# A hybrid S5 and retention block on 8 cores: the input and output products and the scan move from GpSimd to VectorE, the sums of squares and all state evictions to ScalarE, the shifted lags to GpSimd's DMA queue

### Which function is being tuned?

```python
h = rms_norm(x, norm_pre)
u_s, z_s, q, k, v, z_r, gl_s, gl_r = jnp.split(h @ w_in, SPLIT_IDX, axis=-1)
y_s = s5_mixer(u_s, ...) * jax.nn.silu(z_s)
y_r = retention(q, k, v) * jax.nn.silu(z_r)
m = jax.nn.sigmoid(gl_s) * (y_s @ w_proj_s5) + jax.nn.sigmoid(gl_r) * (y_r @ w_proj_ret)
x = x + rms_norm(m @ w_out, norm_post)

# s5_mixer: 64 groups of 16 inputs, 64 complex states each
bu_re = jnp.einsum('blgh,gph->blgp', uf, bb_re)
bu_im = jnp.einsum('blgh,gph->blgp', uf, bb_im)
_, _, xr, xi = lax.associative_scan(combine, (a_re, a_im, bu_re, bu_im), axis=1)
y = einsum('blgp,ghp->blgh', xr, c_re) - einsum('blgp,ghp->blgh', xi, c_im) + d_skip * uf
g = jax.nn.gelu(y)
out = g * jax.nn.sigmoid(g @ w_glu + b_glu)
```

### What was edited?

VectorE makes the input products and the output products in whole 128x1024 operations, one part every one or two window steps, and runs the scan in 16 parts at the m steps. ScalarE squares and sums rows of x, for which 16 more tiles of 512 KB are streamed in the first 17 window steps; its sums go to a root, a reciprocal, a diagonal matrix and one matmul per half. ScalarE evicts both halves of every state. The products' turns begin earlier, the key rotations are spread over more steps, the first S5 outputs come one v step later, and GpSimd's own queue loads the shifted lags right after each clearing.

```diff
+    def rows_for_norms(n):
+
+        if 1 <= n <= 16:
+            i = (n - 1) % 8
+            entries.append(("s", 4 * (i // 2) + 2 * ((n - 1) // 8) + i % 2, 2, len(steps) - 1))
...
-NORM_AT = {window_at(7): 0, window_at(31): 1}
+NORM_AT = {window_at(15): 0, window_at(30): 1}
+ROOT_AT = {window_at(10): 0, window_at(19): 1}
 SIGNS_AT = window_at(15)
 SCALE_AT = window_at(18)
-TURN_AT = {window_at(n): j for j, n in enumerate((26, 27, 28, 29, 30, 33, 34, 35))}
+WINDOW_AT = {window_at(n): j for j, n in enumerate((19, 21, 23, 25, 27, 29, 30, 32))}
+M3_AT = {window_at(n): j for j, n in enumerate((33, 34, 35, 36, 37, 38, 39, 40))}
+TURN_AT = {window_at(n): j for j, n in enumerate((21, 23, 26, 28, 29, 31, 33, 34))}
...
-K_AT = {**{window_at(n): (b,) for b, n in enumerate((8, 9, 11, 12))}, T_W: (4, 5, 6), T_W + 2: (7,)}
+K_AT = {**{window_at(n): (b,) for b, n in enumerate((11, 12, 13, 14))}, T_W: (4, 5), T_W + 1: (6,), T_M + 1: (7,)}
 K_HEAD_AT = {T_W + 1: (0, 1, 2, 3, 4, 5), T_W + 2: (6,)}
-K_REST_AT = {T_W + 1: (0, 1, 2, 3), T_W + 3: (4, 5, 6)}
+K_REST_AT = {T_W + 2: (0, 1), T_W + 4: (2, 3), T_M: (4,), T_M + 2: (5, 6)}
+SCAN_AT = {nth("m", n): parts for n, parts in ((3, (0,)), (4, (1,)), (5, (2,)), (6, (3,)), (7, (4,)), (8, (5,)), (9, (6,)), (10, (7,)),
+                                               (11, (8, 9)), (12, (10, 11)), (13, (12, 13)), (14, (14,)), (15, (15,)))}
 QK_TURN_AT = T_OWN + 2
...
-Y_AT = {V_STEPS[4 + n]: range(2 * n, 2 * n + 2) for n in range(8)}
-G_COLUMNS_AT = V_STEPS[13]
+Y_AT = {V_STEPS[5 + n]: range(2 * n, 2 * n + 2) for n in range(8)}
+G_COLUMNS_AT = V_STEPS[14]
...
-            def load_shifted_lags(t):
-
-                if t == 0:
-                    sp.wait_ge(lags_stored, 16)
-                rows = GROUP * (t + 1)
-                sp.wait_ge(m1_cleared, min(t + 1, STEP - 1))
-                sp.dma_start(m1[0:rows, t, :], lags_d[P - rows:P, :]).then_inc(m1_loaded, 16)
 
...
-            stores_after = {first_entry_after(after("u", job)) - 1: job for job in range(1, 5)}
+            stores_after = {first_entry_after(after("u", job) + 1): job for job in range(1, 5)}
...
-            def by_halves(dst, a, b, op, done=pool_step):
-
-                for half in (slice(0, 4), slice(4, 8)):
-                    pool.tensor_tensor(dst[:, half], a[:, half], b[:, half], op).then_inc(done, 1)
-                if done is pool_step:
-                    count[0] += 2
-                    pool.wait_ge(pool_step, count[0])
...
-            def scan():
-                pool.wait_ge(scan_factors_ready, 1)
-                for half in range(2):
-
-                    pool.wait_ge(state_act, 8 * (half + 1))
-                    pool.wait_ge(state_dve, 8 * (half + 1))
-                    if half == 0:
-
-                        for stored in m3_stored:
-                            pool.wait_ge(stored, 4 * 16)
-                    else:
-                        pool.wait_ge(u_own_taken, 8)
-                        pool.wait_ge(step_in_full, 8)
-
-                    for level in range(3):
-                        for first in range(0, CHUNKS >> level + 1, 16):
-                            last = half == 0 and level == 2
-                            carry(level, (first << level + 1) + (1 << level) - 1, 1 << level, 16, slice(16 * half, 16 * half + 16),
-                                  half_scanned if last else None)
-
-
-                for level, first, n in ((3, 7, 7), (4, 31, 3), (5, 15, 2), (6, 47, 1), (3, 111, 1), (2, 111, 2), (1, 111, 4)):
-                    carry(level, first, 1 << level, n)
-                carry(0, 111, 1, 8, done=scan_done)
 
             def clear_m1():
 
                 pool.wait_ge(sc_act, 2)
                 pool.wait_ge(sc_dve, 3)
-                for t in range(STEP - 1):
-                    pool.memset(m1[:, t, :], 0.0).then_inc(m1_cleared, 1)
+                pool.wait_ge(lags_stored, 16)
+                for t in range(STEP):
+                    if t < STEP - 1:
+                        pool.memset(m1[:, t, :], 0.0).then_inc(m1_cleared, 1)
+                        pool.wait_ge(m1_cleared, t + 1)
+                    rows = GROUP * (t + 1)
+                    pool.dma_start(m1[0:rows, t, :], lags_d[P - rows:P, :]).then_inc(m1_loaded, 16)
...
+                if source == "s":
+                    m, i = index // 4, index % 4
+                    n = NORM_ENTRIES.index(e)
+                    for k in range(2):
+                        b = 2 * i + k
+                        if n or k:
+                            act.wait_ge(squared, 2 * n + k)
+                        A.activation(square_of[:, :], src[:, k, :], ACT.Square, accum_out=norm_ssq[:, b, m:m + 1]).then_inc(squared, 1)
...
-                    if index:
-                        act.wait_ge(squares_added, index)
-                    A.activation(squares[:, :, :], src, ACT.Square).then_inc(squared, 1)
...
+            def root_norm(half):
+                act.wait_ge(norm_summed, half + 1)
+                act.wait_ge(eps_ready, 1)
+                blocks = slice(4 * half, 4 * half + 4)
+                A.activation(rstd[:, blocks], rstd[:, blocks], ACT.Sqrt, scale=1.0 / D_MODEL, bias=eps_sb[:, 0:1]).then_inc(std_ready, 1)
+
+            def set_diagonals(half):
+                act.wait_ge(norm_ready, half + 1)
+                act.wait_ge(consts_loaded, 6 * 16)
+                if half:
+                    act.wait_ge(norm_full, 1)
+                for b in range(4):
+                    A.activation(norm_diag[:, b, :], eye_sb[:, :], ACT.Copy, scale=rstd[:, 4 * half + b:4 * half + b + 1]).then_inc(diag_set, 1)
+
             def take_norm(t, half):
                 act.wait_ge(norm_full, half + 1)
-                act.wait_ge(eps_ready, 1)
-                bank = other_set(t)
-                blocks = slice(4 * half, 4 * half + 4)
-                A.activation(rstd[:, blocks], psum[:, bank, 0:4], ACT.Sqrt, scale=1.0 / D_MODEL, bias=eps_sb[:, 0:1]).then_inc(std_ready, 1)
-                A.activation(rstd_bc[:, HALF * half:HALF * half + HALF], psum[:, bank + 3, :], ACT.Sqrt, scale=1.0 / D_MODEL,
-                             bias=eps_sb[:, 0:1]).then_inc(std_ready, 1)
+                A.activation(rstd_bc[:, HALF * half:HALF * half + HALF], psum[:, other_set(t) + 3, :], ACT.Copy).then_inc(norm_spread, 1)
...
-                    A.activation(state[64 * par:64 * par + 64, :, 0, 4 * j:4 * j + 4].rearrange("p c k -> p k c"),
-                                 psum[0:64, state_bank(t, j) + par, :].rearrange("p (k c) -> p k c", k=4), ACT.Copy).then_inc(state_act, 1)
+                    for r in range(2):
+                        A.activation(state[64 * par:64 * par + 64, :, r, 4 * j:4 * j + 4].rearrange("p c k -> p k c"),
+                                     psum[64 * r:64 * r + 64, state_bank(t, j) + par, :].rearrange("p (k c) -> p k c", k=4), ACT.Copy
+                                     ).then_inc(state_act, 1)
...
+            def sum_norm(half):
+
+                dve.wait_ge(squared, 16 * (half + 1))
+                blocks = slice(4 * half, 4 * half + 4)
+                V.tensor_reduce(rstd[:, blocks], norm_ssq[:, blocks, :], AX_X, ALU.add).then_inc(norm_summed, 1)
...
-            def add_squares(n):
-                half, i = n // 8, n % 8
-                dve.wait_ge(squared, n + 1)
-                if i:
-                    dve.wait_ge(squares_added, n)
-                    V.tensor_tensor(square_sum[:, :, :], square_sum[:, :, :], squares[:, :, :], ALU.add).then_inc(squares_added, 1)
-                else:
-                    if half:
-
-                        dve.wait_ge(norm_full, 1)
-                    V.tensor_copy(square_sum[:, :, :], squares[:, :, :]).then_inc(squares_added, 1)
-                if i == 7:
-                    dve.wait_ge(squares_added, n + 1)
-                    V.tensor_tensor(square_sum[:, 0, :], square_sum[:, 0, :], square_sum[:, 1, :], ALU.add).then_inc(half_squared, 1)
...
+            def coefs(a, gs):
+                return a[:, gs, :].unsqueeze(2).broadcast_to([P, 8, STEP, GROUP])
+
+            def window_part(j):
+
+                gs = slice(8 * j, 8 * j + 8)
+                pows = [a[:, 0:8, gs][:, ::-1, :].rearrange("p i g -> p g i").unsqueeze(3).broadcast_to([P, 8, STEP, GROUP])
+                        for a in (pow_re, pow_im)]
+                part = window[:, j % 2]
+                if j:
+                    dve.wait_ge(window_ready, j)
+                else:
+                    dve.wait_ge(inputs_scaled, 3)
+                if j >= 2:
+
+                    dve.wait_ge(m2_full, j - 1)
+                V.tensor_tensor(part, coefs(bb_p, gs), pows[0], ALU.mult).then_inc(dve_step, 1)
+                V.tensor_tensor(win_tmp[:, :, :, :], coefs(bb_q, gs), pows[1], ALU.mult).then_inc(dve_step, 1)
+                count[0] += 2
+                dve.wait_ge(dve_step, count[0])
```

(133 more changed lines are left out.)

111 lines of the change are left out of this document (35 added, 76 removed).

### Where does the old version spend its time?

How to read it: one execution, slowest core, us unless ns; L and a number is a source line. 1 busy time by engine, 2 the same in 40 slices (tenths; PEclk the granted TensorE clock), 3 DMA queues, 4 the chain that set the end, 5 groups by cost and what they waited for, 6 DMA issues and landing times.

```text
span 841.1 us, 9328 instructions; the slowest of 8 cores (817.5 to 841.1 us)
## 1 busy us (share of the span) xinstructions
PE 740.5 (88%) x3538; PEld 605.8 (72%) x3538; DVE 553.9 (66%) x488; ACT 384.4 (46%) x430; POOL 401.3 (48%) x397
## 2 busy tenths in 40 slices
PE   7999999849999999999259989799972997898995
PEld 5888888648888887888238868587862786686664
DVE  5876379551536687467996679868450347487886
ACT  6631344242235443466325655455440345375664
POOL 5888609857389996005960079996030101001100
PEclk9999999868888888999769999899986999899998
DMA  8766364544268989999527857587558759499994
GB/s 232 214 182 198 104 150 142 116 168 163 97 191 254 275 272 259 304 311 312 175 62 225 260 199 239 181 256 254 189 148 239 250 194 313 158 288 334 335 328 165
DMA packets 68956, 183.66 MB, mean 218 GB/s; under 512 B 23072, under 2 KB 23216, under 8 KB 68656
## 3 DMA queue, kind: packets, MB, share of 16 engines
q1 hardware_dynamic: 60544, 156.16, 60.7%
q10 hardware_dynamic: 5328, 16.26, 5.7%
q0 software_dynamic: 3040, 10.66, 3.7%
HBM read 165.75 MB, written 17.30 MB: 218 GB/s over the span
## 4 chain that ended last, share of the span: by engine, by line
PE 62%; DVE 20%; DMA 10%; issue 3%; ACT 3%; SPq 1%; ACTq 0%; DVEq 0%; POOLq 0%
PE psum L1537 19%; PE psum L1538 18%; PE psum L1539 18%; DVE rests L1197 9%; DMA raw<-in_wstream 6%; PE psum L1746 2%; DMA m<-lags_d 2%; DVE x_lo L1192 2%; DMA raw<-in_xT 2%; ACT heads L939 2%; DVE square_sum L1225 1%; PE psum L1769 1%; DVE u_stage L1307 1%; DMA gain_sb<-in_gain_in 1%; DVE kz_lo L1297 1%
## 5 line engine op out<-in xcount | busy, mean ns | idle before, releaser
L1197 DVE TENSOR_TENSOR rests<-raw,heads 128x1024 fp32r<-128x1024 f32 (+1 forms) x256 | 367.0, 1454 | 247.2 <-ACT heads L939 236.9
L939 ACT ACTIVATE heads<-raw 128x1024 fp32r<-128x1024 f32 (+1 forms) x256 | 268.2, 1052 | 377.8 <-PE psum L1539 245.2
L1537 PE MATMUL psum<-heads,x_hi 128*128 128x512 f32 x360 | 148.0, 411 | 34.0 <-DVE rests L1197 22.0
L1538 PE MATMUL psum<-heads,x_lo 128*128 128x512 f32 x360 | 145.3, 404 | 0.0
L1539 PE MATMUL psum<-rests,x_hi 128*128 128x512 f32 x360 | 145.2, 403 | 0.0
L1537 PEld LDWEIGHTS psum<-heads,x_hi 128*128 128x128 f32 x360 | 70.9, 197 | 52.3 <-DVE rests L1197 23.7
L1537 PE MATMUL psum<-x_hi,heads 128*128 128x512 f32 x256 | 105.7, 413 | 0.0
L1538 PE MATMUL psum<-x_hi,rests 128*128 128x512 f32 x256 | 104.5, 408 | 0.0
L1539 PE MATMUL psum<-x_lo,heads 128*128 128x512 f32 x256 | 104.3, 407 | 0.0
L1539 PEld LDWEIGHTS psum<-rests,x_hi 128*128 128x128 f32 x360 | 70.8, 197 | 15.2
L1538 PEld LDWEIGHTS psum<-heads,x_lo 128*128 128x128 f32 x360 | 71.1, 198 | 12.9
(11 more groups left out here) (227 smaller groups left out, 1228.9 us busy)
## 6 DMA issues: line engine op xcount, KB each, us to landing
raw<-in_wstream SPq DMA_DIRECT2D x240, 512.0 KB, 6.3
raw<-in_xT SPq DMA_DIRECT2D x16, 512.0 KB, 6.3
raw<-in_xrow SPq DMA_DIRECT2D x12, 512.0 KB, 5.3
turned<-u_stage SPq DMA_DIRECT2D x16, 256.0 KB, 4.6
m2d<-m_stage ACTq DMA_DIRECT2D x8, 512.0 KB, 3.1
m3d<-m_stage POOLq DMA_DIRECT2D x8, 512.0 KB, 6.8
u_ring<-turned ACTq DMA_DIRECT2D x8, 512.0 KB, 6.7
m_ring<-m2d ACTq DMA_DIRECT2D x8, 512.0 KB, 9.8
```

The costliest lines, as they stand in the source:

```text
L939: A.activation(heads[:, n % HEADS_RING, 0:tiles, :], src[:, 0:tiles, :], ACT.Copy).then_inc(head_ready, 1)
L1197: V.tensor_tensor(rests[:, e % RAW_RING, 0:tiles, :], src[:, 0:tiles, :], hi[:, 0:tiles, :], ALU.subtract).then_inc(rest_ready, 1)
L1537: T.matmul(bank, a_hi, b_hi, start=first, stop=False)
L1538: T.matmul(bank, a_lo, b_hi, start=False, stop=False)
```

### How long did it take before?

| what | before |
|---|---|
| median of 3 runs | 838.69 us (834.33 to 839.03) |
| the profiled execution's own time | 842.85 us |
| span of its slowest core, which the profile shows | 841.1 us |
| spans of the eight cores | 817.5 to 841.1 us |
| busy: TensorE, VectorE, ScalarE, GpSimd | 740.5, 553.9, 384.4, 401.3 us |
| chain that ended last: TensorE, VectorE, DMA | 62%, 20%, 10% of the span |
| granted TensorE clock of that core, mean | 0.909 |
| HBM read, written | 165.75 MB, 17.30 MB |

### Faster or slower?

The kernel now needs 1.4% more time.

The changed kernel takes 849.0 us (median; 847.9 to 849.7), the kernel before 838.5 us: a ratio of 1.0138, 95% interval 1.0108 to 1.0168. It is 1.4% slower; 811 us was predicted.

What follows compares the result with a forecast made beforehand. TensorE, busy 88% of the span, was taken to bound the kernel. Terms of -9, -14, -12, -5, +8 and +4 us gave -28 us, from 838.7 to about 811 us, range 792 to 834.

Steps and rivals of the forecast that it cites:

- the first turn: TensorE's 10.8 us wait for lags at the first window turn, paced by GpSimd making the input products: -9 us.
- the scan: Scan on VectorE, in parts of about 5 us in steps that VectorE nearly fills already: +8 us.
- the shifted lags: TensorE's 15.5 us wait for shifted lags read back, issued behind the weight stream in SyncE's queue: -12 us.
- The last key blocks: Key block stretch at 400 us, fewer blocks in one heap: -14 of its 24.6 us without a matmul.
- the faster remainders: Weight remainders delayed in 480 to 560 us, where GpSimd is busy 31.5 and 38.6 of 40 us: -5 us.
- The row loads: 16 further loads of 512 KB in the first 90 us: +4 us.
- The strongest way to end slower: State-stage scan delays remainders one for one (+42 us), early loads starve the start (+8); about 850 us; over 1% slower 0.07.

### Why was the prediction wrong?

The prediction was 811 us, the kernel took 849.0. It summed by how long VectorE's operations last and how slow GpSimd makes them. That part was right: remainders of 128x1024 went from 1460 to 1234 ns, and VectorE took on the products and the scan and was still busy no longer than before (527 us; "near 550" was said). It failed in the step from there to the path, in what it said of the first turn (a gain of 9 us, where the stretch lost 10.1) and of the scan (a net cost of 3 us, where the stretch lost 17.2): it did not ask what stands behind what in the fixed order of VectorE's and ScalarE's instructions. It also put the norm's new path at nothing, and took the shifted lags to be held by one queue alone.

**The main cause.** In several places the change put an operation that frees PSUM banks, and so lets TensorE go on, behind work that TensorE does not yet need. With the window turns put back to window step 26 on, past most of the x tiles' loads (and the second norm one step later), and nothing taken off VectorE, the kernel took 832.0 us, 0.9894 of the kernel before. With the copies of the m sums taken ahead of the scan parts, and nothing else altered, it took 839.1 us, 0.9995. With both, and the norm's and turns' evictions ahead of the tile splits, it took 818.9 us, 0.9783. So where the same work stands in the streams is worth 3.5% of the kernel, more than the 1.4% that the change lost, and with the order mended the moves of work are a gain of 2.2%. Of the third edit no run shows a gain on top of the two others.

Point by point, by the ends of TensorE's steps (medians over cores; the kernel before from one execution, with single stretches some us uncertain):

- *The first window turn was to gain 9 us, as GpSimd no longer paces it.* The stretch from window step 19 to 31 grew from 96.7 to 106.8 us. GpSimd's pacing went, but the turns now began at step 21, amid the loads of the second half's x tiles. A load is issued when a step ends and lands 3 to 8 us later, the two engines wait for it, and the evictions of the turn come behind it: TensorE stood for 11.4 us in one place, 3.5 of them for the next part's products, which stood ahead of one eviction. With the turns late the stretch took 84.1 us. With the turns left early and the evictions taken ahead of the splits it took 97.3 us, and the wait for the products rose to 8.0 us. So the pacing by the engine that makes the products is not gone either: it went from GpSimd to VectorE and is smaller.
- *The last key blocks were to gain 14 of 24.6 us.* This term had the right sign and was too small: 22.9 us, and 3.2 more up to m step 3. With the scan put back on GpSimd alone, the key stretch took 23.4 us instead of 9.8. So 13.6 us of the 22.9 come from the scan leaving GpSimd; the other 9.3 go with the rest of the change, the spread of the key operations among it, which no run took by itself.
- *The scan was to cost 8 us and the faster remainders to give back 5.* From m step 3 to 15 the stretch grew by 17.2 us. Of these, 11.0 are the scan parts standing ahead of the four operations that empty the sums' banks, at three job ends; that much went when the order was turned round. With the scan back on GpSimd the stretch took 127.5 us, so the rest hangs on the scan too; how, no run shows. The remainders were hardly what TensorE waited for (10.1 us in all). The move of the scan as a whole is nearly neutral: with it undone the kernel took 851.4 us.
- *The row loads were to cost 4 us.* Up to window step 15 the kernel lost 15.6 us. The loads' bytes are 3.6 of them (step 15 ended at 113.2 us with an eighth of the bytes), so the term was right for what it named. What it left out is one step: step 14 ends 3.2 us later than before, step 15 another 12.4. The norm's matmul now stands ahead of step 15 and needs the banks of the first key job, and the key blocks stood one to a step behind fresh tiles. TensorE waited 8.3 us for them, the norm's matmul took 1.1 us, and the step itself 3.0 us longer than before, as the granted clock was at 0.50 after the wait (core 1). With the first four blocks done by step 12 instead of 14, and ahead of the splits, step 15 ended 7.0 us sooner on the same cores.
- *The shifted lags were to gain 12 us by leaving SyncE's queue.* From the start of the clearing to the first output matmul it took 24.0 us before and 22.9 after, a gain of 1.1 us (medians of the eight cores). The queue did hold the loads: the last one landed 15.3 us after its issue before and 9.1 after. What the term left out is that this was paid back in two places. GpSimd now issues each load only behind its own clearing, so the last was issued 12.4 us after the clearing began, where SyncE had issued it after 8.8. And GpSimd's queue issues the loads of the output factors (`m_ring`) behind the lags: the first of them, which the output matmuls need too, landed after all the lags, and TensorE went on 1.3 us after the last lag load had landed. The 4.6 us gained up to v step 5 are nearly given back by step 15 (+3.9).
- *The strongest way to end slower was to be the scan delaying remainders one for one, at 850 us.* The time fits the 849.0 us by luck, the way does not: TensorE's wait for remainders fell from 30.3 to 10.1 us.

The quiet GpSimd gave nothing between window steps 31 and 47 either (163.7 and 163.8 us), though remainders there had been up to 2.3 us long (core 1): TensorE had not been waiting for them.

### What carries over to other kernels?

When work moves to an engine that executes in order, list for each step what stands between a matmul group's end and the operation that frees its PSUM banks; put that operation first, and fillers such as scan parts or products, and above all the splits of tiles that are still being loaded, behind it. A total of busy time that stays level says nothing of this. Before pricing a queue as the cause of a late load, look in the trace at both its issue and its landing, and at what the new queue will issue behind it: here the loads landed 6 us faster and were issued 4 us later. When one edit gives little, see whether a second wait of the same kind stands right behind it, as with the key blocks, where each edit gave 1 to 2 us and both 7. And taking evictions ahead puts something else behind: here the products, for which TensorE then waited.

### What did the runs show of the hardware?

GpSimd's cost to VectorE is large and depends on what GpSimd runs. From 480 to 600 us the subtraction of 128x1024 float32 took 1223 ns on average in the changed kernel, where GpSimd is quiet, and 1782 with the scan on GpSimd. In the kernel before its median was 1928 ns from 464 to 590 us on core 1. In the changed kernel GpSimd is busy for 34.1 of the 40 us from 40 to 80 us, with operations of 128x64 that take about 0.5 us each, and there the median is 1226 ns. Minimum, median and maximum of these two:

```profile
L1197 DVE TENSOR_TENSOR rests<-raw,heads x52: 683/1928/2371, 465.8 to 588.7; 128x1024 fp32r<-128x1024 f32 x49, 128x512 fp32r<-128x512 f32 x3
L1125 DVE TENSOR_TENSOR rests<-raw,heads x8: 1224/1226/1726, 38.9 to 78.1; 128x1024 fp32r<-128x1024 f32 x8
```

The Trainium skill, page "SBUF — State Buffer", section "SBUF: two separate sides", says that VectorE operations with two SBUF inputs and GpSimd operations that read SBUF take turns at one pair of ports, each holding it for a whole instruction. These rows agree: the subtraction has two SBUF inputs, and its mean grows by 559 ns when nothing but the scan is put back on GpSimd.

A pause of TensorE costs more than its length. In the changed kernel the turn at 165 us, after TensorE had stood for 6.3 us, took 4.18 us for 16 matmuls; the turn at 240.7 us, with no such wait before it, took 1.96 us for as many on the chain that ended last:

```profile
165.09 4.18 PE L1737 MATMUL psum<-turner,window 128*128 128x144 f32 x16 [6.28 <-DVE lags L1320]
```

In the stretch from 160 to 200 us the granted clock was 0.70 of full speed on average; from 360 to 400 us, where TensorE was busy throughout, it was 1.00.
